# Hybrid decoder layer on 8 cores: projections of the un-normed input, stored by token mod 8 in four parts, with the norm applied to their results

## The chip, the cores and the metric

The kernel runs on all 8 NeuronCores of one Trainium2 chip. The time is the device time of the slowest core in microseconds (us). Every core executes the same program on data of its own, and no core waits for another.

## What is computed

The reference is one decoder layer, run for a prompt of 1024 tokens and for 8 samples of 4 new tokens, with D = 1024 features, all in fp32. What matters here is its first part:

```python
def rmsnorm(x, g):
    y = xf * lax.rsqrt(jnp.mean(xf * xf, axis=-1, keepdims=True) + EPS)
    return (y * g).astype(x.dtype)

z = xn @ p['w_in']                 # xn = rmsnorm(x, norm_mix);  w_in: 1024 x 2560, columns q | k | v | u
q = rope_partial(rmsnorm(q, p['q_norm']), pos) * (HEAD_DIM ** -0.5)
k = rope_partial(rmsnorm(k, p['k_norm']), pos)
for g, (win, dil) in enumerate(((128, 1), (512, 4), (2048, 16))):   # 4 heads of 64 in each head group
    ...                            # query t reads keys t, t-dil, ..., t-win
y, h_re, h_im = s5_scan(u, s0_re, s0_im, p)     # 16 groups of 16 channels, 64 complex states each
```

Then come the output projection, cross-attention of 4 heads over 256 memory tokens (whose keys and values are projections of the normed memory, the keys normed again), and a gated feed-forward with a causal convolution. The token norm is one factor per token, so it may be applied to a projection's result. For keys and queries, which are normed per head, it cancels but for the EPS: the head's own norm then needs EPS times the token's mean square, plus EPS squared, as its small term.

## The kernel before, in words

Each core owns 128 prompt tokens and one sample. It projects what its tokens need: the keys and values of up to 1024 tokens (group 2), 642 (group 1) and 258 (group 0), the u channels of 1024 tokens, queries of 134 rows (2 before its own, 128, and the sample's 4). The input lies with features on partitions, in `XW` [128, 8, 1028].

TensorE's work is a list of units (`dense_units`, L83): a unit is 8 matmuls over the 8 feature tiles, each issued as two instructions (so "x16"), into one of `MM` = 3 PSUM banks. The list of the input stage: keys of group 2 (6 units of 344, 344 and 340 columns, two feature tiles each), 8 value units of group 2, VX, 8 U units, UX, then groups 1 and 0 the same way, and 6 Q units. V and U units have the tokens as the stationary operand: `XW[:, k, t:WIN:8]`, every eighth token, for group 2 and U, every fourth for group 1 (L1475, L1477). VX and UX project 8 extra tokens. Then come 8 MK units, the memory's keys. Weights come in panels of 1 MB through a ring of 4 slots; SyncE (SP) issues nearly all loads in the order of its program and waits, before each panel, for the last unit of the panel that held its slot.

Each engine runs its own program in order, and semaphores link them:

- **TensorE** (from L1452): after warming matmuls on `ones` (`stay_awake`), `window_sums` adds the squares over the partitions, for each quarter of the input. Then, in the loop over units, `main(i)`, the head sums of the unit before (`head_sums`, L1560), and a step of the state space model if `steps` has one at that unit: `input_weights` (transposes WBR and WBI, waits for semaphore `wb`), `impulses` (waits for `ca`), `chunks`, `additions`, `sample_additions`, `state_outputs` (waits for `fs_ok`). The positions stand in `WB_AT`, `MZ_AT`, `UT_AT`, `L_AT`, `MEM_AT`, `Y_AT`. A unit waits until the bank of the unit three before it has been emptied (`taken`).
- **ScalarE**: the squares of each quarter (`window`, L633), the root of the mean (`root`, L627), then it empties the banks: for a K or Q unit a copy to `zs` and squares to `zq` (L736, L737), for V and U a copy (L747); behind a K or Q unit the root of its head sums (`head_root`).
- **VectorE**: for each quarter a fold of the squares (`halves`, L984), the reciprocal (L992), and `XW = XW * gain * r` over 6 of the 8 feature tiles (L996); GpSimd does the other 2 (L519, L525). Then for each K or Q unit `head_norm` (reciprocal L1007, product L1010) and `rotate` (shuffle L1021, products L1022 and L1023, sum L1046). The tables of the state space model are made in `discretise`: small operations from L1095 on, the input weights WBR, WBI (6 operations of 1024 columns, the last at L1134), and CA (6 of 1152). `tables` runs before head_norm of the seventh K unit, together with the norm of the memory (`memory_rows`, L1190, L1192); `states`, `final_states` come later.
- **GpSimd**: the powers of the state matrix (L544 to L549, written to ER, EI), the transfer of the impulse responses to `TZ` (L575), and the outputs.

Of the kernel before, what the change touches and what calls it, by code (L numbers as in the profile page):

```python
# [20 lines left out]
P = 128  # L21
# [8 lines left out]
XC = WIN + DT  # L30
CHUNK = XC // 4
# [15 lines left out]
K_CHUNKS = [[262], [324, 322], [344, 344, 340]]  # L47
V_TILES = [2, 5, 8]
V_AT = [0, 2, 7]
EX = 8  # L50
# [35 lines left out]
def dense_units():  # L86
# [7 lines left out]
    for g in (2, 1, 0):  # L94
# [97 lines left out]
def build(nc, I, O):  # L192
# [14 lines left out]
    cols = sb("cols", [P, NCOLS])  # L207
    XA = sb("XA", [P, KT, ROWS])
# [16 lines left out]
    with ExitStack() as s:  # L225
        XW = sb("XW", [P, KT, XC], scope=s)
        XEX = sb("XEX", [P, KT, 32], scope=s)
    with ExitStack() as s:
        kmT = sb("kmT", [P, 2 * X, NMEM], scope=s)
        Vm = sb("Vm", [P, 2, D], scope=s)  # L230
        SQM = sb("SQM", [P, KT, NMEM], scope=s)
    sb("window", [P, KT * (XC + 32)])


    with ExitStack() as s:
        KT2, KT1, KT0 = sb("KT2", [P, 2, 8, P], scope=s), sb("KT1", [P, 2, 642], scope=s), sb("KT0", [P, 2, 258], scope=s)
# [3 lines left out]
    sb("keys_values", [P, 2 * (8 * P + 642 + 258) + sum(V_TILES) * GW + 32])  # L240
# [6 lines left out]
    with ExitStack() as s:  # L247
        U = sb("U", [P, 16, CH, 16], scope=s)
        UT = sb("UT", [P, 16, P], scope=s)
        sb("pad_u", [P, 16], scope=s)  # L250
        rope = sb("rope", [P, 2, XC], scope=s)
        zs, zq, kn = (sb(n, [P, 2, 344], scope=s) for n in ("zs", "zq", "kn"))
# [14 lines left out]
        FS = sb("FS", [P, 2, 2, GH], scope=s)  # L267
        zT = sb("zT", [P, 2, ROWS], scope=s)
# [94 lines left out]
    xm_ld, xm_sq, xm_st, xm_rt, xm_n = (sem("xm_" + n) for n in ("ld", "sq", "st", "rt", "n"))  # L363
    k2_st, k2_rt, k2_n = (sem("k2_" + n) for n in ("st", "rt", "n"))
# [4 lines left out]
    q2_st, q2_v, q2_rt, q2_n, qxm0 = (sem(n) for n in ("q2_st", "q2_v", "q2_rt", "q2_n", "qxm0"))  # L369
# [76 lines left out]
    def _(sp):  # L446
# [12 lines left out]
        sp.dma_start(XW[:, :, 0:CHUNK], I["xw"][0]).then_inc(x_ld[0], 16)  # L459
# [1679 lines left out]
```

## Time and profile before

| | us |
|---|---|
| median of 3 runs | 499.06 (497.67 to 559.99) |
| the profiled execution | 497.33 |
| its span on the slowest core | 495.6 (all cores 493.2 to 495.6) |
| granted TensorE clock, mean of every core | 0.993 |

The rows below are of the slowest core. In a timeline, a row is: start in us, duration in us, engine, line, operation, output<-inputs, shape, count of instructions; in brackets the idle time before it and what ended it. In a row by form: count | busy us in all, mean ns of one | idle before. LDWEIGHTS run beside matmuls and have rows of their own, which are not shown.

### The profile page before, as it was taken

The numbers are of one execution on the slowest core, as the hardware profiler recorded it, in microseconds if no ns is written. First come the engines' busy times: TensorE is split into PE (matmuls) and PEld (weight loads), VectorE is DVE, ScalarE is ACT, GpSimd is POOL, SyncE is SP. The second block draws the span as 40 slices with busy tenths as digits, with TensorE's granted clock in tenths as the row PEclk, the third lists the DMA queues.
The fourth block names the chain that finished last, engine by engine and source line by source line (L and its number), as shares of the span: only waits on it lengthen the run. The fifth ranks groups of instructions, "written<-read, shape, count | busy, mean of one in ns | idle before, by whom it ended". The sixth has DMA issues, their size and how long they took to land.

```text
span 495.6 us, 8969 instructions; the slowest of 8 cores (493.2 to 495.6 us)
## 1 busy us (share of the span) xinstructions
PE 479.5 (97%) x3606; PEld 429.6 (87%) x3606; DVE 270.4 (55%) x820; ACT 143.5 (29%) x352; POOL 74.2 (15%) x122
## 2 busy tenths in 40 slices
PE   6889999999999899999999999899999999999998
PEld 6766699899768878788878889897899999999997
DVE  0687998980028459685356433237127777776000
ACT  2322214201123121144625263124315333232000
POOL 1561005994022100500000000000000000000000
PEclk9899999999999999999989999999999999999999
DMA  6992020020023412584942335999367888865790
GB/s 175 306 326 112 2 85 2 0 85 1 1 85 102 33 71 101 101 202 131 330 146 89 94 130 194 315 339 350 113 223 274 276 282 303 285 209 184 240 298 32
DMA packets 18121, 82.11 MB, mean 166 GB/s; under 512 B 2476, under 2 KB 7452, under 8 KB 10880
## 3 DMA queue, kind: packets, MB, share of 16 engines
q1 hardware_dynamic: 16976, 79.76, 48.3%
q0 software_dynamic: 1104, 1.78, 3.0%
q8 instruction: 28, 0.46, 0.4%
q14 instruction: 13, 0.11, 0.1%
HBM read 79.22 MB, written 1.72 MB: 163 GB/s over the span
## 4 chain that ended last, share of the span: by engine, by line
PE 53%; DVE 6%; DMA 4%; ACT 3%; issue 1%; POOL 1%; SPq 0%; DVEq 0%; ACTq 0%
PE pair L1514 44%; DMA W<-in_w_xq 3%; DVE rs L1007 1%; DMA TZ<-MZ 1%; PE pair L1526 1%; POOL TZ L575 1%; PE pair L1915 1%; PE pair L1603 1%; PE pair L1767 1%; PE pair L1718 1%; PE pair L1887 1%; ACT L627 1%; PE pair L1638 0%; ACT Sn L852 0%; PE pair L1749 0%
## 5 line engine op out<-in xcount | busy, mean ns | idle before, releaser
L1514 PE MATMUL pair<-XB,W 128*128 128x134 f32 x832 | 96.4, 277 | 1.4 <-DMA W<-in_w_xq 1.4
L1514 PEld LDWEIGHTS pair<-XB,W 128*128 128x128 f32 x832 | 95.8, 189 | 1.6 <-DMA W<-in_w_xq 1.6
L1514 PE MATMUL pair<-W,XW 128*128 128x256 f32 x368 | 88.9, 400 | 0.0
L1514 PEld LDWEIGHTS pair<-W,XW 128*128 128x128 f32 x368 | 85.9, 315 | 1.9 <-issue 0.4
L1514 PE MATMUL pair<-XW,W 128*128 128x134 f32 (+5 forms) x288 | 66.9, 386 | 1.9 <-issue 1.9
L1514 PEld LDWEIGHTS pair<-XW,W 128*128 128x128 f32 x288 | 47.4, 190 | 19.6 <-issue 4.7
L1007 DVE RECIPROCAL rs<-rs 128x134 f32<-128x134 f32 (+5 forms) x18 | 31.9, 1772 | 48.4 <-ACT rs L627 48.4
L1514 PE MATMUL pair<-A,W 128*128 128x134 f32 x352 | 40.5, 277 | 0.0
L1514 PEld LDWEIGHTS pair<-A,W 128*128 128x128 f32 x352 | 40.4, 189 | 0.0
L960 ACT ACTIVATE cv<-UB,cols 128x134 f32<-128x134 f32 x44 | 21.9, 499 | 52.0 <-DVE UB L1404 43.1
L1514 PE MATMUL pair<-XA,W 128*128 128x134 f32 x256 | 31.8, 278 | 0.0
L1514 PEld LDWEIGHTS pair<-XA,W 128*128 128x128 f32 x256 | 30.4, 190 | 0.0
L1514 PE MATMUL pair<-XM,W 128*128 128x256 f32 x128 | 30.2, 394 | 0.0
L1514 PE MATMUL pair<-W,XM 128*128 128x256 f32 x128 | 29.8, 383 | 0.0
L1514 PEld LDWEIGHTS pair<-XM,W 128*128 128x128 f32 x128 | 24.9, 198 | 3.8 <-issue 0.4
L1514 PEld LDWEIGHTS pair<-W,XM 128*128 128x128 f32 x128 | 23.5, 190 | 3.6 <-issue 0.7
L736 ACT ACTIVATE zs<-pair 128x134 f32<-128x134 f32 (+5 forms) x18 | 7.0, 388 | 59.2 <-PE pair L1514 59.1
L1448 DVE TENSOR_TENSOR Y<-hT,pair 128x128 f32<-128x128 f32 x8 | 2.3, 288 | 35.2 <-PE pair L1514 35.2
L1349 DVE TENSOR_TENSOR hT<-hT,pair 128x134 f32<-128x134 f32 x16 | 4.7, 295 | 30.0 <-PE pair L1514 30.0
L1419 DVE TENSOR_TENSOR UB<-pair,rs 128x130 f32<-128x130 f32 x44 | 12.9, 293 | 14.1 <-PE pair L1514 13.6
L747 ACT ACTIVATE V<-pair 128x256 f32<-128x256 f32 x15 | 5.7, 383 | 43.7 <-PE pair L1514 43.7
L1428 DVE SCALAR_TENSOR_TENSOR cv<-UB,cols,cv 128x134 f32<-128x134 f32 x44 | 15.8, 358 | 1.6
(343 smaller groups left out, 637.2 us busy)
## 6 DMA issues: line engine op xcount, KB each, us to landing
W<-in_w_up SPq DMA_DIRECT2D x22, 1024.0 KB, 6.2
W<-in_w_down SPq DMA_DIRECT2D x16, 704.0 KB, 5.9
W<-in_w_in SPq DMA_DIRECT2D x10, 1024.0 KB, 6.3
W<-in_w_xkv SPq DMA_DIRECT2D x8, 1024.0 KB, 12.9
XW<-in_xw SPq DMA_DIRECT2D x4, 1028.0 KB, 14.7
W<-in_w_out SPq DMA_DIRECT2D x4, 1024.0 KB, 6.0
W<-in_w_xq SPq DMA_DIRECT2D x4, 1024.0 KB, 18.8
W<-in_w_xo SPq DMA_DIRECT2D x4, 1024.0 KB, 19.2
```

The costliest lines, as they stand in the source:

```text
L575: pool.dma_start(TZ[16 * j:16 * j + 16, :, 16 * j:P], MZ[:, :, 0:P - 16 * j]).then_inc(tz_st, 16)
L627: return nc.scalar.activation(out, src, ACT.Sqrt, scale=1.0 / width, bias=eps[:src.shape[0]])
L736: nc.scalar.activation(zs[:, q % 2, 0:n], src[:, 0:n], ACT.Copy)
L747: nc.scalar.activation(dst, src, ACT.Copy).then_inc(ev_a, 1)
L960: nc.scalar.activation(cv[:, s, g], UB[:, s, g, 2:], ACT.Identity, scale=col("conv_w", 4 * NF + g * NF + f), bias=col("conv_b", g * NF + f ...
L1007: link(nc.vector.reciprocal(r, r))
L1419: nc.vector.tensor_tensor(UB[:, f % 2, g, 0:HALO + OWN], bank[i % MM][:, 0:HALO + OWN], r[:, 0:HALO + OWN], ALU.mult)
L1428: nc.vector.scalar_tensor_tensor(cv[:, s, g], UB[:, s, g, 0:ROWS], col("conv_w", g * NF + f), cv[:, s, g], ALU.mult, ALU.add).then_inc(cvd, 1)
L1514: ins = nc.tensor.matmul(out, *pairs[k], start=k == (6 if early else 0), stop=k == (5 if early else len(pairs) - 1))
L1526: ins = nc.tensor.matmul(out, ones[:], src[:, k], start=k == 0, stop=k == src.shape[1] - 1)
L1603: ins = nc.tensor.matmul(bank[6 + j][64 * l:64 * l + 64, P * g:P * g + P], wt[:, 4 * a + g, 64 * l:64 * l + 64], UT[:, 2 * (4 * a + g) + l ...
L1718: ins = nc.tensor.matmul(out[rows, P * y:P * y + P], q[:, rows], keys, start=True, stop=True)
```

## The change

The input is stored by token mod 8: eight classes of 128 tokens, each followed by one pad column (the sample's 4 tokens stand in the pads of classes 0 to 3), so `PITCH` is 129, and four parts of two classes have 258 columns each. Each part lands in a buffer of its own (`stage`) and VectorE multiplies it by the gain `norm_mix` into `XW`; nothing is divided by the token's root mean square. A second copy of the last tokens, in natural order, and the 8 extra tokens lie behind the classes. The projections of group 2 and U go part by part: two K units, two V, two U. The units of group 1 read 81 columns of each of four classes (324 in all); a value unit of group 1 takes 64 tokens of each of two classes, into 64 rows of the output each. K units of groups 1 and 0 stand ahead of the V units. The token factors come from products: one-column matmuls of the folded squares with `ones` give them per partition for V and U copies (`RT`, a scale of the copy), and the row of `EPS` times the mean square (`e_c`) is added in the head norms; GpSimd's queue carries parts of it across to partitions for the other V units. The memory is projected un-normed as well, and its load waits until the V units of group 1 have read `XW`, where it now lies. The first part and the first panel are loaded in halves; `cols` is loaded by ScalarE's queue. VectorE folds the squares of a part fully (1032, 516 and 258 columns), so that their sum takes one matmul. The tables are cut into `discretise`, `powers`, `chunk_weights` and `state_weights`, and each is given a place between the parts.

The diff, cut to its core:

```diff
-XC = WIN + DT
-CHUNK = XC // 4
+NCL = 8
+PITCH = WIN // NCL + 1
+CW = NCL * PITCH
+CHUNK = 2 * PITCH
...
-K_CHUNKS = [[262], [324, 322], [344, 344, 340]]
...
+K_CHUNKS = [[TW], [ZW, ZW], [CHUNK] * 4]
...
+    pk, pv, pu = panel("w_in", 5), panel("w_in", 8), panel("w_in", 9)
+    for c in range(4):
+        units += [("K", 2, ct, c, (pk,)) for ct in range(2)]
+        units += [("V", 2, t, None, (pv,)) for t in (2 * c, 2 * c + 1)]
+        units += [("U", 0, t, None, (pu,)) for t in (2 * c, 2 * c + 1)]
+    units += [("VX", 2, 0, None, (pv,)), ("UX", 0, 0, None, (pu,))]
+    for g in (1, 0):
         p = panel("w_in", 3 + g)
         units += [("K", g, ct, x, (p,)) for x in range(len(K_CHUNKS[g])) for ct in range(2)]
+    for g in (1, 0):
         p = panel("w_in", 6 + g)
         units += [("V", g, t, None, (p,)) for t in range(V_TILES[g])] + [("VX", g, 0, None, (p,))]
...
-    WB_AT = [unit_of("U", 4), unit_of("U", 6)]
-    MZ_AT = [unit_of("UX"), unit_of("K", 7)]
-    UT_AT = [unit_of("V", 8), unit_of("V", 10)]
-    L_AT = [unit_of("V", 12), unit_of("K", 10)]
-    MEM_AT = unit_of("V", 5)
+    WB_AT = [unit_of("V", 6), unit_of("U", 6)]
+    MZ_AT = [unit_of("K", 8), unit_of("K", 10)]
+    UT_AT = [unit_of("K", 13), unit_of("V", 9)]
+    L_AT = [unit_of("V", 10), unit_of("V", 12)]
+    MEM_AT = unit_of("Q", 2)
...
+        ks, ws = half(0)
+        sp.dma_start(stage[0][:, ks], I["xc"][0][:, ks]).then_inc(x_half, 16)
+        sp.dma_start(slot(0)[:, ks].rearrange("p k n -> p (k n)"), I["w_in"][PANELS[0][1]][:, ws]).then_inc(w_half, 16)
+        ks, ws = half(1)
+        sp.dma_start(stage[0][:, ks], I["xc"][0][:, ks]).then_inc(x_ld[0], 16)
+        sp.dma_start(slot(0)[:, ks].rearrange("p k n -> p (k n)"), I["w_in"][PANELS[0][1]][:, ws]).then_inc(w_ld[0], 16)
...
+        sp.wait_ge(z_n, KQ.index(unit_of("K", 11)) + 1)
+        sp.dma_start(wglu[:], I["w_glu"]).then_inc(wg_ld, 16)
+        weights(n_mk - 1, n_mk)
+        sp.wait_ge(mm, unit_of("VX", 1) + 1)
+        sp.dma_start(XM, I["mem"]).then_inc(xm_ld, 16)
+        weights(n_mk, n_mk + SLOTS - 1)
...
+        pool.wait_ge(x_e, 4)
...
+        for y in range(2):
+            for t in range(CLS):
+                first = PITCH * (CLS * y + t) + K1_A
+                to_rows(RT[64 * y:64 * y + 64, 8 + t:9 + t], e_c[0:1, first:first + 64])
+        for y in range(2):
+            to_rows(RT[:, 12 + y:13 + y], e_t[0:1, 10 + P * y:10 + P * y + P])
+        to_rows(RT[0:EX, 14:15], e_t[0:1, 0:EX])
...
+        def token_roots(c):
+
+            act.wait_ge(x_st, c + 1)
+            root(bank[7][:, 0:2], RT[:, 2 * c:2 * c + 2], D).then_inc(rt_rt, 1)
...
+            act.wait_ge(z_v, q + 1)
+            nc.scalar.activation(rs[:, q % 2, 0:n], rs[:, q % 2, 0:n], ACT.Sqrt).then_inc(z_rt, 1)
...
+        def gain(c, ks=range(KT)):
+
+            for k in ks:
+                ins = nc.vector.tensor_scalar(XW[:, k, CHUNK * c:CHUNK * c + CHUNK], stage[c][:, k], col("norm_mix", k), None, ALU.mult)
+                if c == 0:
+                    ins.then_inc(x_g, 1)
+            if c:
+                ins.then_inc(x_g, 1)
...
+        def fold(c):
+
+            dve.wait_ge(x_sq, c + 2)
+            y = sq[:, c % 2]
+            for n in (4, 2, 1):
+                nc.vector.tensor_tensor(y[:, 0:n], y[:, 0:n], y[:, n:2 * n], ALU.add).then_inc(x_h, 1)
+                if n > 1:
+                    dve.wait_ge(x_h, 3 * c + (1 if n == 4 else 2))
...
+        def row_means(c):
+
+            dve.wait_ge(x_st, c + 1)
+            nc.vector.tensor_scalar(e_c[:, CHUNK * c:CHUNK * c + CHUNK], bank[5][:, 0:CHUNK], EPS / D, EPS * EPS, ALU.mult, ALU.add)\
+                .then_inc(x_e, 1)
+
+        def token_scales(c):
+
+            dve.wait_ge(rt_rt, c + 1)
+            at = slice(2 * c, 2 * c + 2) if c < 4 else slice(8, 14)
+            ins = nc.vector.reciprocal(RT[:, at], RT[:, at])
+            if c == 4:
+                ins = nc.vector.reciprocal(RT[0:EX, 14:15], RT[0:EX, 14:15])
+            ins.then_inc(rt_n, 1)
...
+            dve.wait_ge(z_st, q + 1)
+            if q:
+                dve.wait_ge(z_n, q)
+            if kind == "Q" or g == 0:
+                dve.wait_ge(x_et, 1)
+            else:
+                dve.wait_ge(x_e, x + 1 if g == 2 else 4)
+            nc.vector.scalar_tensor_tensor(wide(rs[:, q % 2], kind, g, n), wide(bank[3 + q % 2], kind, g, n), 1.0 / E,
+                                           columns(kind, g, x, e_c[:], e_t[:, EX:EX + TW]), ALU.mult, ALU.add).then_inc(z_v, 1)
...
+        def chunk_weights():
+
+            dve.wait_ge(x_sq, 4)
+            dve.wait_ge(x_g, 11)
...
+        def memory_gain():
+
+            dve.wait_ge(x_sq, 6)
             for k in range(KT):
-                ins = nc.vector.scalar_tensor_tensor(XM[:, k], XM[:, k], col("norm_mem", k), rm[:], ALU.mult, ALU.mult)
-            ins.then_inc(xm_n, 1)
+                ins = nc.vector.tensor_scalar(XM[:, k], XM[:, k], col("norm_mem", k), None, ALU.mult)
+            ins.then_inc(x_g, 1)
+            for m, n in enumerate((4, 2, 1)):
+                nc.vector.tensor_tensor(XMsq[:, 0:n], XMsq[:, 0:n], XMsq[:, n:2 * n], ALU.add).then_inc(x_h, 1)
+                dve.wait_ge(x_h, 12 + m + 1)
+
+        def memory_means():
...
+        for c in range(4):
+            row_means(c)
+            token_scales(c)
+            head_norm(2 * c)
+            if c < 3:
+                next_gain(c + 1)
+            head_norm(2 * c + 1)
+            if c < 3:
+                fold(c + 1)
+            rotate(2 * c)
+            rotate(2 * c + 1)
+            if c == 1:
+                discretise()
+            if c == 2:
+                powers()
+                gain_tail()
+            if c == 3:
+                chunk_weights()
+        token_scales(4)
+        state_weights()
+        scaled_ones()
+        for q in range(8, 14):
+            head_norm(q)
+            if q > 8:
                 rotate(q - 1)
-                before[q]()
+            if q == 10:
+                feedthrough()
+        rotate(13)
+        states(0)
+        states(1)
+        memory_gain()
+        final_states()
+        for q in range(14, 20):
...
-                    xs = [XW[:, k, t:WIN:8] for k in range(KT)]
...
+                    xs = [XW[:, k, PITCH * t:PITCH * t + P] for k in range(KT)]
...
-                    xs = [XW[:, k, FIRST_OWN - MAX_BACK + t:FIRST_OWN:CLS] for k in range(KT)]
+                    for k in range(KT):
+                        for y in range(2):
+                            first = PITCH * (CLS * y + t) + K1_A
+                            ins = nc.tensor.matmul(out[64 * y:64 * y + 64, 0:WB], XW[:, k, first:first + 64], w[:, k],
+                                                   start=k == 0, stop=k == KT - 1)
+                    ins.then_inc(mm, 1)
+                    return
...
+            pe.wait_ge(x_h, 3 * i + 3)
+            if i:
+                pe.wait_ge(x_e, i)
+                pe.wait_ge(rt_rt, i)
+            y = sq[:, i % 2, 0]
+            nc.tensor.matmul(bank[5][:, 0:CHUNK], ones[:], y, start=True, stop=True)
+            for r in range(2):
+                ins = nc.tensor.matmul(bank[7][:, r:r + 1], y[:, PITCH * r:PITCH * r + P], ones[:, 0:1],
+                                       start=True, stop=True)
+            ins.then_inc(x_st, 1)
...
+            pe.wait_ge(x_h, 15)
+            pe.wait_ge(l_r, 2)
+            column_sums(bank[7][:, 0:NMEM], XMsq[:, 0:1], x_st)
```

## Rows read from the trace of the kernel before

**Rows 1.** Page, busy time of the engines over the span

```profile
PE 479.5 (97%) x3606; PEld 429.6 (87%) x3606; DVE 270.4 (55%) x820; ACT 143.5 (29%) x352; POOL 74.2 (15%) x122
```

**Rows 2.** Timeline of TensorE, start of the kernel

```profile
12.80 3.30 PE L1526 MATMUL pair<-sq,ones 128*128 128x257 f32 x8 [3.54 <-DVE sq L984]
...
18.26 2.01 PE L1526 MATMUL pair<-sq,ones 128*128 128x257 f32 x8 [0.68 <-DVE sq L984]
...
29.11 4.86 PE L1514 MATMUL pair<-XW,W 128*128 128x344 f32 x16 [1.86 <-issue]
...
40.76 4.79 PE L1514 MATMUL pair<-XW,W 128*128 128x344 f32 x16
...
45.96 4.79 PE L1514 MATMUL pair<-XW,W 128*128 128x344 f32 x16
```

**Rows 3.** Busy time by stretch: PE, PEld, DVE, ACT, POOL, granted clock, DMA share, GB/s

```profile
0.00:8.00 8.00, 6.96 (x39) 6.96 (x40) 0.00 (x0) 1.49 (x2) 1.11 (x9) 1.00 0.54 129
8.00:12.00 4.00, 1.26 (x12) 1.07 (x10) 0.48 (x1) 1.92 (x1) 0.30 (x1) 1.00 0.85 252
12.00:14.00 2.00, 1.20 (x4) 1.06 (x5) 0.74 (x1) 0.00 (x0) 2.00 (x2) 0.83 1.06 334
14.00:16.00 2.00, 2.00 (x6) 1.54 (x6) 0.00 (x0) 0.97 (x1) 0.48 (x1) 0.50 0.93 331
```

**Rows 4.** Timeline of ScalarE: squares of the first two quarters; later the UT copies

```profile
9.56 1.92 ACT L633 ACTIVATE sq<-XW 128x2056 f32<-128x2056 f32 x1 [7.33 <-DMA XW<-in_xw]
15.03 1.92 ACT L633 ACTIVATE sq<-XW 128x2056 f32<-128x2056 f32 x1 [3.54 <-DMA XW<-in_xw]
...
167.93 1.09 ACT L694 ACTIVATE UT<-pair 128x512 f32<-128x512 f32 x2 [3.87 <-DMA TZ<-MZ]
```

**Rows 5.** Page, DMA issues: weight panels of the input projection

```profile
W<-in_w_in SPq DMA_DIRECT2D x10, 1024.0 KB, 6.3
```

**Rows 6.** Timeline of TensorE, input stage

```profile
65.83 19.25 PE L1514 MATMUL pair<-W,XW 128*128 128x256 f32 x80
84.92 3.62 PE L1526 MATMUL pair<-XMsq,ones 128*128 128x256 f32 x16
...
159.63 7.75 PE L1514 MATMUL pair<-W,XW 128*128 128x256 f32 x32
...
176.96 1.09 PE L1603 MATMUL pair<-UT,WBR 128*64 128x128 f32 x16
...
190.67 3.62 PE L1514 MATMUL pair<-W,XW 128*128 128x256 f32 x16
194.12 0.60 PE L1560 MATMUL pair<-zq,mats 128*128 128x262 f32 x2
...
219.68 3.62 PE L1514 MATMUL pair<-XM,W 128*128 128x256 f32 x16
```

**Rows 7.** Timeline of VectorE, the tables of the state space model

```profile
78.07 0.07 DVE L1095 MEMSET PR<- 128x8 f32 x1 [0.41 <-ACT sm L672]
...
85.02 1.23 DVE L974 TENSOR_TENSOR WBR<-PR,BpR 128x1024 f32<-128x1024 f32 x1
...
92.58 1.36 DVE L974 TENSOR_TENSOR CA<-PR,Cin 128x1152 f32<-128x1152 f32 x1
```

**Rows 8.** VectorE's instructions by form

```profile
L992 DVE RECIPROCAL rs<-rs 128x257 f32<-128x257 f32 x4 | 7.0, 1756 | 1.2 <-ACT rs L627 1.2
...
L1192 DVE SCALAR_TENSOR_TENSOR XM<-XM,cols,rm 128x256 f32<-128x256 f32 x8 | 6.1, 833 | 0.0
...
L984 DVE TENSOR_TENSOR sq<-sq 128x1028 f32<-128x1028 f32 x3 | 3.7, 1225 | 15.7 <-ACT sq L633 15.7
...
L1385 DVE TENSOR_SCALAR Px<-Px,xst 128x256 f32<-128x256 f32 x4 | 1.4, 354 | 0.1
...
L1010 DVE SCALAR_TENSOR_TENSOR kn<-zs,cols,rs 128x262 f32<-128x262 f32 x2 | 1.0, 492 | 0.1
...
L1046 DVE TENSOR_TENSOR KT<-kn,tq 128x258 f32<-128x258 f32 x2 | 0.8, 421 | 0.0
```

More of the change, by code:

```diff
@@ L222, in col, with mem_vals @@
         return cols[:, a + i:a + i + n]
-    with ExitStack() as s:
[L226 to L236, printed above, removed]
+    XW = sb("XW", [P, KT, XP])
+    XM, kmT, XMsq = (XW[:, :, NMEM * i:NMEM * i + NMEM] for i in (0, 1, 3))
+    SQM = XMsq
+    def mem_vals(m, j):
+        return XW[:, 4 * m + j, 2 * NMEM:2 * NMEM + XE]
+    with ExitStack() as s:
+        KT2, KT1, KT0 = sb("KT2", [P, 2, 8, P], scope=s), sb("KT1", [P, 2, NCL, K1_W], scope=s), sb("KT0", [P, 2, 258], scope=s)
         V = sb("V", [P, sum(V_TILES), GW], scope=s)
@@ L267, in build @@
         FS = sb("FS", [P, 2, 2, GH], scope=s)
+        with ExitStack() as s2:
+            e_c = sb("e_c", [P, CW], scope=s2)
         zT = sb("zT", [P, 2, ROWS], scope=s)
@@ L457, in first_panel, with half @@
             return UNITS[unit_of(kind)][-1][0]
-        sp.dma_start(XW[:, :, 0:CHUNK], I["xw"][0]).then_inc(x_ld[0], 16)
-        sp.dma_start(cols[:], I["cols"]).then_inc(cols_ld, 16)
-        for i in range(1, 4):
-            if i == 2:
-                weights(0, 1)
-            sp.dma_start(XW[:, :, CHUNK * i:CHUNK * i + CHUNK], I["xw"][i]).then_inc(x_ld[i], 16)
+        def half(n):
+            return slice(4 * n, 4 * n + 4), slice(4 * WB * n, 4 * WB * n + 4 * WB)
+        ks, ws = half(0)
@@ L1002, in head_norm @@
+        dve.wait_ge(cols_ld, 16)
+        dve.wait_ge(x_half, 16)
+        gain(0, range(4))
+        dve.wait_ge(x_ld[0], 16)
+        gain(0, range(4, KT))
+        fold(0)
         def head_norm(q):
@@ L1015, in rotate @@
             n = K_CHUNKS[g][x] if kind == "K" else ROWS
-            first = K_FROM[g] + sum(K_CHUNKS[g][:x]) if kind == "K" else FIRST_ROW
             z = kn[:, q % 2, 0:n]
+            zw, tw = (wide(y, kind, g, n) for y in (kn[:, q % 2], tq))
+            if q == 0:
+                dve.wait_ge(rope_ld, 16)
+            if q == 2:
+                dve.wait_ge(rope_c_ld, 16)
+            if q == 12:
+                dve.wait_ge(rope_t_ld, 16)
+            cos, sin = (columns(kind, g, x, rope[:, y], rope_t[:, y]) for y in range(2))
             dve.wait_ge(z_n, q + 1)
@@ L1288, in _ @@
         memory_norm(2)
+        dve.wait_ge(rt_rt, 6)
+        nc.vector.reciprocal(RM[:], RM[:]).then_inc(rt_n, 1)
         copy_p(1)
@@ L1952, in build, with in_classes @@
     c.close()
+def in_classes(x):
+    body = x[..., :WIN].reshape(*x.shape[:-1], WIN // NCL, NCL).swapaxes(-1, -2)
+    pads = np.concatenate([x[..., WIN:], np.zeros((*x.shape[:-1], NCL - DT), x.dtype)], -1)
+    return np.ascontiguousarray(np.concatenate([body, pads[..., None]], -1).reshape(*x.shape[:-1], CW))
 def shape_constants(core):
@@ L2041, in core_inputs @@
     tokens = by_feature(np.concatenate([window, a["x_sample"][core]]))
+    classes = in_classes(tokens)
+    extra = [K_FROM[1], K_FROM[1] + 1, K_FROM[0], K_FROM[0] + 1, *range(WIN, WIN + DT)]
     con = shape_constants(core)
```

466 lines of the change are left out of this document (247 added, 219 removed).

## The prediction, made before the changed kernel was run

> **What bounds the kernel now.** I read the page first, then the timelines of each engine for the input stage (29 to 220 us). TensorE is busy for 479.5 of the span's 495.6 us [rows 1]; after its first projection it has hardly a gap, so an edit counts by what it does to TensorE's instructions and to the moments at which TensorE has to wait. VectorE is busy for 55% only, but on one long in-order program, and that is the thing to watch here. The start is the visible loss: the first projection begins at 29.11 us [rows 2], since each quarter first needs squares, sums, root, reciprocal and product; what fills the time is warming matmuls and sums. The last fixed point is the first MK unit at 219.68 us [rows 6]; the change leaves the 275.9 us behind it nearly alone. So the sum is made for the stretch up to there, and set against the profiled execution (497.33 us, span 495.6). Its time stands 1.7 us under the median of the runs shown.
>
> **The earlier start.** The first projection then needs half of a part and half of a panel, 1.06 MB with `cols` 1.18 MB. That is the volume of the first quarter with `cols` before, whose landing let ScalarE begin at 9.56 [rows 4]; I take 9.8 us, bounds 8 (129 GB/s brought 1.03 MB by then [rows 3]) and 11. Gain: 29.1 - 9.8 = 19.3 us. The second halves make 2.23 MB in all, the volume of two quarters and `cols`, which were there at 15.0 [rows 4]. The first four feature tiles of two units last 16 instructions, 3.5 us, to 13.3, so TensorE waits 1.7 us. The next panels need about 1.3 and 2.4 MB more; at 331 GB/s [rows 3] they come at about 19 and 27, when TensorE wants them.
>
> **TensorE's own work.** Stationary tokens at a stride of 8 cost 19.1 us for 80 instructions (65.83 to 84.92), 3.82 a unit; contiguous ones 3.45 (190.67 to 194.12) [rows 6]. The pads make all 16 V and U units of group 2 contiguous: 16 x 0.37 = 5.9 us less. Four V units of group 1 (3.8 each, from 159.63 [rows 6]) become 32 instructions of 64 stationary columns. The nearest row is 16 instructions of 64 columns by 128 in 1.09 us [rows 6], some 0.93 without the last one's tail, 58 ns each where 128 columns one behind the other would cost about half of 3.45/16 = 216 ns, or 108: two halves run side by side. So 32 x 116 = 3.7 a unit, 0.4 less in all; the other bound, no overlap, is 6.9 a unit, 12.4 us more. K units of group 2 with head sums: 6 x 5.20 (40.76 to 45.96 [rows 2]) = 31.2 before; 8 x 18 instructions of 258 columns at 0.217 = 31.3 now: +0.1. Window sums lay mostly ahead of the first projection; one (2.0 [rows 2]) lay behind it, and now there are four of 0.7: +0.9. The memory's sums fall from 16 instructions (3.62, some 3.5 without the tail [rows 6]) to 2: -3.1. Together 8.4 us less. All of it is on the path, as TensorE is.
>
> **The new wait for WBR and WBI.** `input_weights(0)` moves to V[6], the third unit of the last part, and waits there for `wb`, which VectorE sets at the end of `chunk_weights`, behind both rotations of that part. Before, it was set at 92.6 [rows 7], long ahead of its reader at U[4]. Now price VectorE's order. A head norm is the new product from PSUM (0.45), ScalarE's root with two hand-overs (0.6), reciprocal 1.76, product 0.49 [rows 8]: 3.3. A rotation is four operations of 0.42 to 0.45 [rows 8]: 1.75. A fold is 1.23 + 0.7 + 0.4 [rows 8]: 2.4. Eight gains of 258 columns at 0.28: 2.2; the nearest row is the one-input product of 256 columns, 0.354 busy with some 0.08 of it overlapping the next [rows 8]. `powers` is 85.02 - 78.07 = 7.0, `chunk_weights` 92.58 - 85.02 = 7.6 [rows 7]. From the head norm of K[4] on, VectorE has 3.3 + 2.2 + 3.3 + 2.4 + 3.5 (two rotations) + 7.0 + 2.2 (tail) + 0.6 + 3.3 + 3.3 + 3.5 + 7.6 = 42.2 us up to `wb`. TensorE has, from the same moment to its arrival at the wait, four V and U units (13.8), two K units (7.0), V[6] (3.45), a window sum (0.7) and three or four head sums (1.5), less 0.5: 26.0. So it stands idle for 16.2 us, and nothing queued behind can start, since its program is in order; ScalarE waits behind it. The bound from below is the chain from the head sums of K[7], which come just before: head norm 3.3, two rotations 3.5, 7.6, in all 14.4. From above, each of VectorE's some 60 operations a tenth dearer: 20.
>
> After an idle stretch the clock is low for a while: behind the 3.5 us of idle before 12.80 the granted clock was 0.50 at 14 to 16 us, the 1.2 GHz level, and eight instructions cost 3.30 us where the same eight cost 2.01 later [rows 2, 3]. With the ten that followed I take 1.8 us for the restart behind the wait, and a third of that for a gap in the start: 2.4.
>
> That row is what the Trainium skill warns of (TensorE: Matmul & The Clock Gate, section "Why this matters for your kernels": no long idle gaps between bursts of matmuls); by the rule, as by the row, the wait costs more than its length. The same skill says of one-input fp32 products with both sides in SBUF that they run two elements a cycle (VectorE: DVE Perf Modes, section "The perf-mode tier table"). The trace agrees at 256 columns: 354 ns against 421 for two inputs of 258 [rows 8]. Without that rule a gain would cost about 0.35 in the row of gains, VectorE's part ahead of `wb` some 1.1 us more, and the time 500.6.
>
> **Smaller waits, one by one.** (a) The memory's load now waits for VX[1], behind a panel: one panel lands in 6.3 us [rows 5], two in about 9.5; then squares 1.9, eight gains and a fold 4.5, final states 1.1: 17.0 us after VX[1], while TensorE reaches `state_outputs`, which waits for it, 13.1 later. That is 3.9; a little of it was there before: +3.5 (0 to 7). (b) `additions(0)` stands right behind the unit whose emptying precedes the UT copies (0.4 + 1.09 [rows 4]): +1.6 (certain within 0.3). (c) TZ's transfer starts when VectorE gets to `feedthrough`; its landing already held UT (3.87 on ScalarE [rows 4]), and VectorE's longer head norms make it later: +1.6 (0 to 5). (d) `state_outputs` of the second half waits for the memory's means behind a head norm and a rotation: +1.8 (0 to 3). (e) VX of group 2 stands right behind copies: +0.5. (f) GpSimd's powers run beside VectorE's head norms; a two-input product of 256 columns took 833 ns beside GpSimd where 262 took 492 without [rows 8]. There is slack: +0.5 (0 to 8). Together 9.5.
>
> The token rows' eleven transfers are queued on GpSimd ahead of the powers. They start with the row means of the last part, before TensorE comes to its long wait, and ScalarE wants them only two units behind it: nothing, as that wait covers them; without it, one landing like a panel's, up to 6.3 us [rows 5]. Behind the MK units only a product of 0.45 is added to each of four memory norms, with VectorE idle between them: nothing; if that cover were gone, 2 us.
>
> **Sum.** -19.3 + 1.7 - 8.4 + 16.2 + 2.4 + 9.5 = +2.1: 497.33 + 2.1 = 499.4, forecast 499.5 us. The gains are real, and the place of one wait gives nearly all of them back.
>
> **Rivals.**
> 1. The wait is hidden: VectorE would be with WBR and WBI before TensorE. For it: it is idle 45% of the time [rows 1]. Against: `chunk_weights` stands behind K[7]'s rotation, so 14.4 us are certain by the order. If I misread it: 499.5 - 16.2 - 1.8 = 481.5.
> 2. Only the smaller terms go well: start at 8, (a), (c), (d) and (f) nothing, wait 14.4, no loss of clock in the start: 499.5 - 1.8 - 7.4 - 1.8 - 0.6 = 488.
> 3. The halves of the group 1 values don't overlap: 32 x 216 ns, +12.4, 512. One mechanism, at V[8] to V[11]; it crosses the 2% from about 6 us a unit. Against it is the 64-column row [rows 6]; for it, that row has another shape.
> 4. VectorE becomes the bound behind the wait too: five more operations per part or unit and GpSimd's powers beside them, as in (f), so that `feedthrough` and `states` come late at K[13] to V[12]. If the 0.34 us per product stays for the some 30 two-input operations between K[8] and V[9], +10: 509.5. It decides once the slack of about 5 us at the UT copies is gone.
>
> **How the numbers follow.** Forecast 0.58 (range 493 to 506), rival 1 0.06, rival 2 0.12, rival 3 0.08, rival 4 0.16. Under 2% (10 us) no verdict can be told from no change here. Faster: rival 1 and half of rival 2, 0.12; slower: rivals 3 and 4, less their lower parts, 0.19; within 2%: 0.69. The range leaves out rival 1 and the ends of 3 and 4: 488 to 511.
>
> **What would show it.** In the profile after: first projection at 9 to 11 us; V and U units of group 2 at 3.45 us; V units of group 1 in 32 instructions of 64 columns in 3.5 to 4 us; one idle stretch of TensorE of 14 to 20 us at about 91, ended by WBI's last operation, with a granted clock of about 0.5 behind it; K[4] to `wb` without gaps on VectorE; the first MK unit at about 222 us, and 276 us from there to the end. If that long wait is missing or under 10 us, the prediction is wrong in its main step, and the time will be under 493.

## The result and the profile after

The changed kernel takes 503.36 us (median of 4 runs, 502.23 to 504.69) against 498.64 for the kernel before (median of three, 497.67 to 499.06): ratio 1.0099, 95% interval 1.0064 to 1.0135. It is 1% slower, less than 2%. Executions in which some cores ran longer at a lower granted clock (one of the kernel before took 559.99 us) are left out of all medians; for experiment 7 and the second kernel of 8 there are no others, so only their traces up to the first MK unit are read, cores 0 to 3, and of experiment 3's trace cores 0 to 5.

The profiled execution took 503.3 us, span 501.5 (core 2, the slowest). The page's busy line answers to [rows 1]: TensorE is busy for 15 us less, in a span 6 us longer. All 15 lie ahead of the first projection, where it was busy for 21.4 us before and for 6.1 now, mostly with warming matmuls; behind it, it is busy as long as before, since the lower clock (below) takes back what the change saves.

```profile
PE 464.2 (93%) x3634; PEld 409.0 (82%) x3634; DVE 279.2 (56%) x895; ACT 148.7 (30%) x363; POOL 63.8 (13%) x122
```

The timeline of TensorE after answers to [rows 2] and [rows 6] (start, length, instruction, in brackets the idle time before it and what ended it):

```profile
9.36 8.89 PE L1680 MATMUL pair<-XW,W 128*128 128x258 f32 x32 [2.23 <-DMA W<-in_w_in]
...
45.81 10.52 PE L1680 MATMUL pair<-W,XW 128*128 128x256 f32 x48
...
107.91 1.97 PE L1737 MATMUL pair<-mats,WBR 128*128 128x128 f32 x8 [16.89 <-DVE WBI L1247]
...
157.83 3.67 PE L1636 MATMUL pair<-W,XW 128*64 128x256 f32 x32
...
168.66 1.94 PE L1760 MATMUL pair<-mats,U 128*128 128x128 f32 x8 [2.92 <-ACT UT L748]
170.54 5.66 PE L1636 MATMUL pair<-W,XW 128*64 128x256 f32 x32
177.75 1.09 PE L1771 MATMUL pair<-UT,WBR 128*64 128x128 f32 x16 [1.55 <-ACT UT L748]
...
204.66 0.60 PE L1688 MATMUL pair<-pieces,mats 128*8 128x256 f32 x2 [3.49 <-ACT pieces L782]
205.19 3.76 PE L1680 MATMUL pair<-XW,W 128*128 128x134 f32 x16
210.29 0.43 PE L1805 MATMUL pair<-TZ,UT 128*32 128x128 f32 x8 [1.35 <-DVE FS L1325]
...
220.54 0.43 PE L1805 MATMUL pair<-TZ,UT 128*32 128x128 f32 x8 [1.33 <-DVE t L1316]
...
226.81 3.62 PE L1680 MATMUL pair<-XW,W 128*128 128x256 f32 x16
```

The reader sees the start 20 us sooner and three units of V and U in 10.5 us, and then how it is lost: one wait of 16.9 us, five of 1.3 to 3.5, and slow units behind the long wait and behind two of the short ones (8.80 for two units of 7.07 together; 5.66 for a unit of 3.67, 3.76 for a Q unit of 2.10). The first MK unit, at 219.68 before [rows 6], is at 226.81. Over the cores it begins at 217.7 to 226.8, mean 223.3, where before it was 217.9 to 220.9, mean 219.3: 4.0 us later on the mean, 5.9 on the latest core, and the kernel's time is that of the slowest. From there to the end are 274.7 us (275.9 before).

The same stretch by windows (columns as in [rows 3]; the granted clock is the third number from the end):

```profile
80.00:90.00 10.00, 10.00 (x50) 8.78 (x49) 9.31 (x57) 1.48 (x5) 0.01 (x1) 1.00 0.22 64
92.00:107.00 15.00, 0.00 (x0) 0.00 (x0) 13.93 (x21) 0.42 (x1) 14.52 (x32) 0.64 0.02 1
108.00:112.00 4.00, 4.00 (x14) 3.55 (x15) 0.00 (x0) 0.00 (x0) 3.53 (x18) 0.50 0.00 0
...
168.00:172.00 4.00, 3.34 (x16) 2.47 (x18) 3.74 (x13) 1.37 (x3) 0.00 (x0) 0.50 0.00 0
```

TensorE does nothing from 92 to 107, VectorE works through, and behind the wait the clock is 0.50, the 1.2 GHz level. VectorE's timeline, K[4]'s head norm and the last of WBI's six operations, with the first of the group behind (against [rows 7]):

```profile
66.59 0.43 DVE L1106 SCALAR_TENSOR_TENSOR rs<-pair,e_c 128x258 f32<-128x258 f32 x1
...
106.59 1.26 DVE L1247 TENSOR_TENSOR WBI<-WBI,t 128x1024 f32<-128x1024 f32 x1
...
120.88 2.08 DVE L1041 TENSOR_TENSOR t<-PI,Cin 128x1152 f32<-128x1152 f32 x1
```

66.59 to 107.85 is 41.3 us, forecast 42.2.

### The profile page after: what moved, and what is told of

It reads as the page before. It is cut to its first block, busy times and chain, and to the rows that moved or that the text cites. A ratio compares the mean times of both kernels' runs of the same rounds, so it can differ in the third digit from the quotient of the medians.

```text
span 501.5 us, 9190 instructions; the slowest of 8 cores (489.8 to 501.5 us)
## 1 busy us (share of the span) xinstructions
PE 464.2 (93%) x3634; PEld 409.0 (82%) x3634; DVE 279.2 (56%) x895; ACT 148.7 (30%) x363; POOL 63.8 (13%) x122
## 4 chain that ended last, share of the span: by engine, by line
PE 68%; DVE 13%; DMA 9%; ACT 6%; issue 2%; POOL 1%; SPq 0%; DVEq 0%; ACTq 0%
PE pair L1680 55%; DMA W<-in_w_xq 3%; DVE rs L1109 2%; DMA XW<-in_mem 2%; PE pair L1636 2%; DMA TZ<-MZ 2%; DMA W<-in_w_in 2%; PE pair L1727 1%; DMA mask<-in_mask 1%; PE pair L1692 1%; PE pair L1771 1%; POOL TZ L623 1%; PE pair L2099 1%; PE pair L2071 1%; DVE tq L1130 1%
## 5 line engine op out<-in xcount | busy, mean ns | idle before, releaser
L1680 PE MATMUL pair<-XW,W 128*128 128x258 f32 (+4 forms) x448 | 101.5, 383 | 2.2 <-DMA W<-in_w_in 2.2
L1680 PE MATMUL pair<-W,XW 128*128 128x256 f32 x432 | 99.4, 386 | 0.0
L1680 PEld LDWEIGHTS pair<-XW,W 128*128 128x128 f32 x448 | 80.9, 199 | 18.6 <-DVE XW L1050 2.4
L1680 PEld LDWEIGHTS pair<-W,XW 128*128 128x128 f32 x432 | 82.2, 193 | 12.6 <-issue 1.6
L1109 DVE RECIPROCAL rs<-rs 128x258 f32<-128x258 f32 (+3 forms) x20 | 32.4, 1619 | 9.3 <-ACT rs L714 9.3
L790 ACT ACTIVATE zs<-pair 128x258 f32<-128x258 f32 (+3 forms) x20 | 7.3, 366 | 56.3 <-PE pair L1680 53.4
L809 ACT ACTIVATE V<-pair,RT 128x256 f32<-128x256 f32 x15 | 7.1, 471 | 48.7 <-PE pair L1680 36.3
L1737 PE MATMUL pair<-mats,WBR 128*128 128x128 f32 x8 | 2.0, 428 | 16.9 <-DVE WBI L1247 16.9
L1636 PE MATMUL pair<-W,XW 128*64 128x256 f32 x128 | 16.6, 419 | 0.0
L1584 DVE SCALAR_TENSOR_TENSOR cv<-UB,cols,cv 128x134 f32<-128x134 f32 x44 | 15.7, 358 | 1.6
L714 ACT ACTIVATE rs<-rs 128x258 f32<-128x258 f32 (+3 forms) x20 | 8.0, 399 | 27.2 <-DVE rs L1106 26.7
L1582 DVE SCALAR_TENSOR_TENSOR cv<-UB,cols,cv 128x134 f32<-128x134 f32 x44 | 15.5, 353 | 0.3 <-ACT cv L1027 0.3
```

Source lines behind the costliest of these rows:

```text
L714: nc.scalar.activation(rs[:, q % 2, 0:n], rs[:, q % 2, 0:n], ACT.Sqrt).then_inc(z_rt, 1)
L790: nc.scalar.activation(zs[:, q % 2, 0:n], src[:, 0:n], ACT.Copy)
L809: nc.scalar.activation(dst, src, ACT.Copy, scale=RT[:n, scale:scale + 1]).then_inc(ev_a, 1)
L1109: link(nc.vector.reciprocal(r, r))
L1582: link(nc.vector.scalar_tensor_tensor(cv[:, s, g], UB[:, s, g, 1:ROWS + 1], col("conv_w", 2 * NF + g * NF + f), cv[:, s, g], ALU.mult, ALU ...
L1584: nc.vector.scalar_tensor_tensor(cv[:, s, g], UB[:, s, g, 0:ROWS], col("conv_w", g * NF + f), cv[:, s, g], ALU.mult, ALU.add).then_inc(cvd, 1)
```

## The experiments

**1. Ask later.** The places at which TensorE asks for WBR and WBI, and what hangs on them, are moved.

```diff
-    WB_AT = [unit_of("V", 6), unit_of("U", 6)]
-    MZ_AT = [unit_of("K", 8), unit_of("K", 10)]
+    WB_AT = [unit_of("UX"), unit_of("K", 9)]
+    MZ_AT = [unit_of("K", 11), unit_of("K", 12)]
...
-            if q == 10:
+            if q == 13:
                 feedthrough()
```

> The changed kernel with the places moved at which TensorE asks for the input weights WBR/WBI and what hangs on them: input weights behind UX and K[9] in place of V[6] and U[6], impulses behind K[11] and K[12] in place of K[8] and K[10], VectorE's feedthrough behind head norm 13 in place of 10. Nothing is left out and VectorE's order is the same otherwise. Theory (the 16.9 us that TensorE stands still for WBI, with the units at the lower clock behind it, give back the gain of the earlier start): the wait of 16.9 goes, some 4 to 8 of it come back as head norms of K[4] to K[7] and the tables that are late now, so about 490, 487 to 494, and the first MK unit at about 214 where it is at 226.8. Rival A (VectorE bounds the input stage whatever TensorE waits for): the wait turns up again at the next units that need VectorE, and the time is 500 to 504 with the first MK unit at 223 or later. Rival B (the loss sits in the spread between cores and in the restarts at the lower clock, not in the wait itself): 495 to 500, with the clock of the slowest core still at 0.97.

Measured: 508.9 and 510.3 us, against 498.4 to 500.0 before on the same chip. None of the three had the time; rival A was nearest in what happened, as waits did turn up again further on and the first MK unit begins at 228.0 (mean of the cores). Timelines of TensorE and, last, of GpSimd:

```profile
107.85 1.22 PE L1737 MATMUL pair<-mats,WBR 128*128 128x128 f32 x8 [3.55 <-DVE WBI L1247]
...
148.18 1.97 PE L1760 MATMUL pair<-mats,U 128*128 128x128 f32 x8 [6.45 <-ACT MZ L739]
...
171.82 1.94 PE L1760 MATMUL pair<-mats,U 128*128 128x128 f32 x8 [12.37 <-ACT UT L748]
```

```profile
161.50 4.49 POOL L623 DMA_DIRECT2D TZ<-MZ  x8 [21.89 <-DVE MZ L1301]
```

The wait shrank to 3.55 as expected, and TensorE, done with K[13] at 141.7, was 15 us ahead of the changed kernel (157.0). Then it stood for 6.45 and 12.37 us. WBR and WBI are the head of a chain: transposes, copies, impulse responses, copies MZ, `feedthrough`, eight transfers of TZ, and only when they have landed ScalarE makes UT. My edit delayed the whole chain, and put `feedthrough` (VectorE's addition into MZ, which releases the transfers) behind head norm 13, whose head sums stand in TensorE's program behind the wait for MZ.

**2. The same with the feedthrough one head norm sooner** (`if q == 12:`).

> The first run's kernel (TensorE asks for WBR/WBI behind UX) with VectorE's feedthrough behind head norm 12 in place of 13. Nothing is left out. Theory (the 12.4 us for UT there came since the feedthrough was queued behind a head norm whose unit TensorE had not begun, and the transfers of TZ take 9.6 us from their issue on top): the feedthrough runs at 151 in place of 161, UT's wait falls to 2 to 4, and the time to 499, 497 to 501. Rival (GpSimd or the copies of MZ hold the transfer in any case): 505 to 509.

Measured: 497.95 (median of 4; ratio to before 0.996, interval 0.990 to 1.002). The transfers were issued at 149.15 in place of 161.50 (core 2), the wait for UT is 2.0 to 2.8 us, and the first MK unit at 217.8 (mean of the cores) in place of 228.0. As expected: one place in VectorE's order was worth 11 us. Asking later, with the chain better placed, gains some 5 us on the changed kernel; of the 16.9 us, 3.5 are still waited for WBI and 6.4 to 6.7 for MZ, since the chain starts late.

**3. Undo the order.** The six products run right behind the powers, in the part before.

```diff
                 powers()
+                chunk_weights()
                 gain_tail()
-            if c == 3:
-                chunk_weights()
```

> The changed kernel with one part of VectorE's order undone: the six products that make WBR/WBI run right behind the powers of part 2, ahead of the gains of the tails and of all of part 3, where the change put them behind part 3. Nothing is left out, and TensorE's order is the change's. Theory (that order on VectorE makes the wait of 16.9 us, and the wait is on TensorE's path): WBI is ready 12.5 us sooner (about 95 in place of 107.5), the wait shrinks to 4 to 5, and the time is 491, 489 to 494, with TensorE behind the wait as before (58.7 us from its end to the end of the wait for UT). Rival A (what the first four runs taught: past the wait a second chain, WBI to MZ to the transfer of TZ to UT, sets the pace, and GpSimd's tables with TZ's clearing, which start 7.5 us later here, end it): the wait for WBI shrinks all the same but the one for UT grows by 5 to 10: 495 to 500. Rival B (the spread of the cores is all that matters): 500 or more.

Measured: 494.9 (median of three, 491.8 to 496.3; ratio 0.9867, interval 0.973 to 1.0006). The times alone are unclear at this spread; the trace decides. On cores 0 to 5 the wait is 3.9, and the one for UT 2.3 to 3.4, about as in the changed kernel (1.6 to 3.3): rival A fell, the chain moves with its head. The first MK unit is at 211.8 on the mean of cores 0 to 5 (223.1 in the changed kernel): 11.3 sooner, near the 12.5 of the theory. The time gained 8.5 and not 12.5; in each of the three runs the cores end 11 to 12 us apart, and the slowest counts.

**4. The memory rows' load first**, ahead of the last panel; and **5. that with `final_states` ahead of `memory_gain`.**

```diff
-        weights(n_mk - 1, n_mk)
         sp.wait_ge(mm, unit_of("VX", 1) + 1)
         sp.dma_start(XM, I["mem"]).then_inc(xm_ld, 16)
+        weights(n_mk - 1, n_mk)
...
-        memory_gain()
         final_states()
+        memory_gain()
```

> The changed kernel with the load of the memory rows XM issued ahead of the weight panel of the last MK unit, where it is issued behind it. Nothing is left out. Theory: XM lands some 2 us sooner, so the wait of TensorE ahead of the Q units for what ScalarE copies behind it (3.49 on the slowest core, 1.05 to 5.51 over the cores) goes to about 1, and with it the restart at the lower clock of about 1.6: 499.5 to 501.5, and cores less apart. Rival (the wait is ended by the transfer's own time beside the panel, not by its place in the queue): no change, 502.5 to 504.5, or a wait for the panel instead.

> The changed kernel with the memory rows' load ahead of the last panel (as in the run with that edit alone) and final_states ahead of memory_gain in VectorE's order. Nothing is left out. Theory (since the load comes sooner, what TensorE waits 3.5 to 3.8 for at the first Q units is FS, queued on VectorE behind the 5 us of the memory rows' gains and additions): that wait goes to under 1 and the Q units behind it run at full clock: 498, 496 to 500. Rival (the memory rows' sums are then late and TensorE waits for them at Q[2] instead): 501 to 503, as with the early load alone.

Measured: 501.9 for the load alone (ratio 1.0052, interval 1.0028 to 1.0077), 497.4 with both (median of 6; 0.9957, 0.9905 to 1.0008). With the load alone the 0.7 to 5.5 us for `pieces` became 0.6 on every core, but on every core the state outputs then waited 3.5 to 3.8 us for FS (core 6):

```profile
202.25 0.43 PE L1805 MATMUL pair<-TZ,UT 128*32 128x128 f32 x8 [3.50 <-DVE FS L1325]
202.61 0.65 PE L1809 MATMUL pair<-CA,HR 64*32 64x128 f32 x8
203.04 0.65 PE L1809 MATMUL pair<-CA,HI 64*32 64x128 f32 x8
203.62 3.26 PE L1680 MATMUL pair<-XW,W 128*128 128x134 f32 x16
```

The lower clock is seen in 0.65 for 0.42 and 3.26 for 2.10. FS was queued on VectorE behind 5.0 us of gains and additions of the memory rows (195.9 to 200.9), and these behind a wait of 4.7 us for the squares of those rows. With the order turned this wait is gone on all cores, the first MK unit is at 217.6 (mean) for 223.3, and no other wait came in its place.

**6. Both edits** (3 and 5).

> The changed kernel with both: products right behind the powers, and memory load and final states first. Nothing is left out. Theory (both waits are on TensorE's path one after the other, so their prices add): 503.4 - 12.5 - 4 = 487, 484 to 490. Rival (one covers the other, or the late tables take it): 491 to 495.

Measured: 484.4 us (484.2 to 484.7); ratio to before 0.9689, interval 0.966 to 0.972. That is 19.0 us off the changed kernel, where the single edits took 8.5 (with a spread of 4.5) and 6.0. The first MK unit (mean of the cores, 0 to 5 for experiment 3) shows the sum more sharply: 11.3 and 5.7 us sooner with one edit, 18.0 with both, so neither covers the other; this version beats both kernels, and its first MK unit begins at 205.4 on the mean. TensorE, core 2:

```profile
94.93 1.09 PE L1736 MATMUL pair<-mats,WBR 128*128 128x128 f32 x8 [3.90 <-DVE WBI L1247]
95.86 7.07 PE L1679 MATMUL pair<-W,XW 128*128 128x256 f32 x32
...
154.26 1.78 PE L1759 MATMUL pair<-mats,U 128*128 128x128 f32 x8 [4.08 <-ACT UT L748]
155.98 4.58 PE L1635 MATMUL pair<-W,XW 128*64 128x256 f32 x32
...
186.15 0.60 PE L1687 MATMUL pair<-pieces,mats 128*8 128x256 f32 x2 [0.61 <-ACT pieces L782]
...
205.22 3.62 PE L1679 MATMUL pair<-XW,W 128*128 128x256 f32 x16
```

**7. One step further**: both edits, WB_AT behind U[6] and UX, MZ_AT behind K[9] and K[10], `feedthrough` ahead of the rotation at head norm 10.

> The kernel with both edits (products right behind the powers, memory load and final states first; 484.5) with TensorE's wait for WBR/WBI one unit later (behind U[6] and UX), the impulses behind K[9] and K[10], and the feedthrough ahead of the rotation behind head norm 10. Nothing is left out. Theory (3.9 us of wait are left and all of them are on the path): 480.5, 479 to 482.5. Rival (the chain WBI, MZ, TZ, UT is already the bound there, as its wait of 3.3 to 4.1 shows, and only what the feedthrough gains is given back): UT's wait grows to 6 or more and the time is 483 to 486.

Its time can't be compared. Up to the first MK unit the gain is 1.2 us on cores 0 to 3 (203.8 for 205.0), not 4: the wait for WBI is gone, but TensorE stands 4.5 us for `pieces`, which ScalarE copies for it, and 3.2 to 3.6 for UT as before. ScalarE is late with `pieces` because, ahead of it in its program, the root of the token rows waits for their transfer (timeline of ScalarE, core 2):

```profile
106.37 0.21 ACT L699 ACTIVATE RT<-RT 128x6 f32<-128x6 f32 x1 [3.66 <-DMA RT<-e_t]
106.93 1.05 ACT L732 ACTIVATE WBR<-pair 128x512 f32<-128x512 f32 x2
107.89 0.36 ACT L782 ACTIVATE pieces<-pair 128x256 f32<-128x256 f32 x1
```

So neither side of the expectation was right in full: a wait took the old one's place, but not the one that the rival named. It is the one that the prediction had put at nothing as long as the long wait covers it, with up to 6.3 us once that wait is gone.

**8. What the clock costs.** `stay_awake(n)` issues matmuls on constants.

```diff
-            pe.wait_ge(wb, 1)
             pe.wait_ge(rt_rt, 4)
+            if y == 0:
+                stay_awake(62)
+            pe.wait_ge(wb, 1)
```

> The changed kernel with 62 matmuls of 128x128 on constants (results never read) ahead of the wait for WBI, so that TensorE is busy through most of it; the wait itself stays. It prices the lower clock behind the wait alone. Theory: the two units behind the wait took 8.8 us where two at full clock take 6.9, and the eight of K ahead of it 1.97, so 2 to 3 us are to be had: 500.5 to 501.5, the first MK unit at about 224.5. Rival B (restarts at the lower clock carry most of the 4 us over the forecast, for they come again at later waits too): 498 to 500. Rival C (the clock is not what the idle cost, something else behind the wait is late as well, VectorE above all): no change, 503 to 504, the time won by the faster units turning up as idle at the next wait for VectorE.

The one time that can be compared is 505.8 us: inconclusive. In its trace 3.0 us of idle were left behind the 14 us of warming, and the two units behind took 7.07 us on two cores but 7.7 to 8.8 on the other six (8.3 to 8.8 in the changed kernel): the edit had done only a part of what it was to do. So a second one with 78:

> The changed kernel with 78 matmuls on constants (results never read) ahead of the wait for WBI in place of the 62 of the second run, where 3.0 us of idle were left and the units behind it still ran at the lower clock. Here they fill the whole wait. Theory (the restart at the lower clock costs 2 to 3 us of TensorE's path: two units 8.8 in place of 7.1, and the transposes ahead of them): from the end of the wait to the end of the one for UT 56 to 57 where it is 58.7 to 60.8, and 500.5 to 502 for the kernel. Rival (the second chain from WBI over MZ to UT does not hang on those units and takes the gain): the same 58.7 or more, and 502.5 to 505.

Core 0:

```profile
89.66 17.58 PE L1701 MATMUL pair<-ones 128*128 128x128 f32 x156
107.07 1.04 PE L1739 MATMUL pair<-mats,WBR 128*128 128x128 f32 x8
107.95 7.07 PE L1680 MATMUL pair<-W,XW 128*128 128x256 f32 x32
...
164.59 1.06 PE L1762 MATMUL pair<-mats,U 128*128 128x128 f32 x8 [2.32 <-ACT UT L748]
```

Without idle the transposes take 1.04 for 1.97 and the two units 7.07, on each of cores 0 to 3, where they took 8.3 to 8.8. From the end of the wait to that of UT's wait, cores 0 to 3 need 57.7 us on the mean, 60.2 in the changed kernel: the lower clock behind the long wait costs 2.5 us of the path. What it brings in time stays unmeasured.

**9. The stride by itself**, in the kernel before; it reads neighbouring tokens and so leaves out the gather.

```diff
-                    xs = [XW[:, k, t:WIN:8] for k in range(KT)]
+                    xs = [XW[:, k, P * t:P * t + P] for k in range(KT)]
```

> The kernel before with one edit: the 16 units V and U of group 2 load their stationary tokens as 128 neighbours and not as every eighth token. It leaves out the gather by token mod 8, so the scan and the values of group 2 work on other tokens; sizes and counts are the same. Theory (a strided stationary load costs TensorE 3.82 a unit where a contiguous one costs 3.45): the units come down to 3.45 and the kernel to 493, 491.5 to 495, as 16 x 0.37 = 5.9 us lie on TensorE's path. Rival (the units are faster but VectorE or ScalarE, which take their results, set the pace): units at 3.45 and the time at 497 to 499.

Measured: 492.5 (ratio 0.9861, interval 0.980 to 0.993), -6.9 us by the ratio for a forecast of -5.9, which lies in the interval; the first MK unit is 6.5 us sooner on the mean. Against the 19.25 for 80 instructions of [rows 6]:

```profile
64.97 17.43 PE L1514 MATMUL pair<-W,XW 128*128 128x256 f32 x80
```

## Why the prediction came out where it did

The forecast, 499.5, is 3.9 us under the 503.4 measured, inside the range. As a forecast of the change it is less good than that looks: the sum said +2.1 on the profiled execution, and the profiled executions differ by 6.0 (the medians by 4.7). Its sign came out right, but where large terms cancel to 2 us, luck has a part in the sign. The terms themselves can be held against the trace.

- **The earlier start.** 9.8 us forecast, 9.36 measured (8.0 to 10.5 over the cores): right. The 1.7 us for the second halves met their number on core 2, where the first 32 instructions take 8.89 us for some 7.2, but for another reason. There is no gap in them; the granted clock is 0.50 from 11 to 14 us, behind the 2.23 us of idle ahead of them (first fence: windows of core 2). Cores 0 and 7, with 3.15 and 2.87 us of idle there, show the same 8.9. Cores 1, 3, 4 and 6, with 0.5 to 1.5 us of idle there, kept the clock and did wait for the second half of the panel, 0.76 to 1.31 us (second fence: TensorE of core 1), and core 5 did neither. So the wait was overpriced, and the lower clock in the start, put at a third of 1.8, cost 1.7 where it came; that the slowest core met the number is luck.

```profile
11.00:12.00 1.00, 1.00 (x3) 0.72 (x3) 1.00 (x5) 0.94 (x1) 0.00 (x0) 0.50 1.04 268
```

```profile
13.98 3.72 PE L1680 MATMUL pair<-XW,W 128*128 128x258 f32 x16 [1.31 <-DMA W<-in_w_in]
```

- **TensorE's own work.** V and U at 3.45, right, and its price shown by experiment 9 (6.5 us at the first MK unit, for 5.9). The halves of 64 columns: 3.7 forecast, 3.62 to 3.67 measured; rival 3 is out. The memory's sums: two instructions, as said.
- **The new wait.** 16.2 forecast, 16.84 to 16.90 on every core. VectorE's operations were priced well (eight gains 2.19 for 2.2). Rival 1 is out, and experiment 3 shows the cause: the order of VectorE alone, undone, takes 13 us off the wait and 11 off the path.
- **The clock behind it.** 1.8 for the restart, 2.5 measured by experiment 8. The Trainium skill (TensorE: Matmul & The Clock Gate, section "Why this matters for your kernels"), which the prediction cites, warns of idle gaps between bursts of matmuls; the rows behind this wait agree.
- **The smaller waits.** Their lengths were forecast well, but they are increases, and the kernel before had waits of its own at the same places: 1.29 us for UT (row below), 0.51 and 0.44 at the Q units, 0.54 at CA. On core 2 the five waits make 2.92 + 1.55 + 3.49 + 1.35 + 1.33 = 10.6 us, 8.4 more than before, and 0.81 + 0.52 at VX and UX are 0.8 more: 9.2 in all, for 9.5.

```profile
168.68 1.06 PE L1592 MATMUL pair<-mats,U 128*128 128x128 f32 x8 [1.29 <-ACT UT L694]
```

- **What was missing behind them** is the lower clock, which the prediction gave only to the long wait and the start. The short waits brought it too: (5.66 - 3.67) + (1.94 - 1.04) + (3.76 - 2.10) = 4.5 us on core 2, worked out from the rows above. That is nearly the whole of the 5.0 us by which the first MK unit (226.8) is later than forecast (221.8); 1.2 came back behind it. Not every core paid it: behind the wait for UT the transposes took 1.94 on cores 1 and 2 and 1.06 or 1.07 on the other six, and core 2 is the slowest core partly for that.
- **Term (a)** is the step that was mis-described, though its size was near: 3.5 forecast, 3.9 on core 2 (3.49 + 1.35, less 0.51 and 0.44). It was told as one chain behind a late transfer, with 4.5 us of VectorE's gains and additions in it. Experiments 4 and 5 show that FS does not need that chain: the load's place in the queue alone gives 1.4 us (1.0 at the first MK unit), and taking FS out from behind the gains another 4.5 (4.7 there).
- **Term (f), rival 4.** GpSimd and VectorE did slow each other far more than 0.5 us (below), but it lay in a stretch in which VectorE had slack; the wait for UT moved with the chain's head in experiment 3, so VectorE is not the bound behind the wait. Rival 4 is out as the cause. What was late at UT was the chain of TZ's transfer, term (c): 1.6 us more than before (2.92 for 1.29), as forecast.
- **The sentence under the sum**, that the place of one wait gives nearly all back, is half right. The wait gives back 16.9 + 2.5 = 19.4, as much as the start brought. But moving the place at which TensorE asks makes the kernel slower still when the chain behind it moves too (experiment 1), and gives back a quarter of it when `feedthrough` is placed well (experiment 2); what gives most is moving VectorE's work.

Open: why the rest of the kernel, 272.0 to 277.1 us long behind the first MK unit over the cores of experiment 6, differs by 5 us between cores, and whether warming pays in time.

## What to carry to other kernels

Remove a long wait first where its result is made, not where it is asked for (here 11.3 us of path against 5.5): the value asked for may be the head of a chain with a transfer in it, and asking later delays the chain. When an in-order engine's work is reordered, list for each value who stands idle for it, and put what feeds another engine ahead of what only the next stage needs; here three such moves (the six products, the memory rows' load, FS) turned a loss of 1% into a gain of 3%. And price the lower clock behind the short idle stretches of TensorE too, not only behind the long one.

## What the runs showed of the hardware

VectorE and GpSimd hold each other up. VectorE's products of 1152 columns took 2.08 us each in the changed kernel, beside GpSimd's products of 512 columns (first fence: GpSimd's timeline there); in experiment 1 the same VectorE instruction met GpSimd's small ones (second fence: VectorE's timeline there). The third fence is GpSimd's timeline in the changed kernel, products of 8 columns while VectorE makes WBI:

```profile
121.71 2.15 POOL L591 TENSOR_TENSOR TZ<-EI 128x512 f32<-128x512 f32 x1
```

```profile
109.28 1.42 DVE L1041 TENSOR_TENSOR t<-PI,Cin 128x1152 f32<-128x1152 f32 x1
```

```profile
105.56 1.06 POOL L590 TENSOR_TENSOR TZ<-ER 128x8 f32<-128x8 f32 x1
106.58 0.20 POOL L591 TENSOR_TENSOR TZ<-EI 128x8 f32<-128x8 f32 x1
```

2.08 for 1.42 on the one, 2.15 for 1.04 on the other (1.04 is GpSimd's in experiment 1, alone), and a product of eight columns that takes 0.20 or 1.06, the longer ones only while VectorE's of 1.26 run (from 108.18 on, with VectorE idle, all take 0.2). That the two take turns, instruction by instruction, is read out of these lengths. The Trainium skill (SBUF — State Buffer, section "SBUF: two separate sides") says that a VectorE operation with two inputs in SBUF and a GpSimd operation that reads SBUF exclude each other for a whole instruction; these rows agree.

The length of an idle stretch alone doesn't tell whether the clock falls. In experiment 6, behind 3.90 us of idle, the transposes of WBR ran in 1.09 on core 2 (above), and behind the same 3.90 us they took 1.97 on core 0:

```profile
94.08 1.97 PE L1736 MATMUL pair<-mats,WBR 128*128 128x128 f32 x8 [3.90 <-DVE WBI L1247]
```

So cores with the same program come apart, and the slowest counts. From the start of those transposes to the first MK unit, with all idle time taken out, every core of the kernel before needs 98.9 us; in the changed kernel it is 102.8 to 106.4. That is one of three things that spread the cores there: they leave the long wait 4.2 us apart (104.88 to 109.10), as they stood already after the first two units (the sums behind them begin at 15.0 to 19.3), and their later waits add up to 9.3 to 13.6 us. In all, the first MK unit begins 9 us apart over the cores, in the kernel before 3.
